# A gated Hawk and HGRN2 decoder block: smaller descriptor scratch, more kept weight pieces, and a changed order of groups

## Chip, cores and metric

The kernel runs on all 8 NeuronCores of one Trainium2 chip, two sequences of the batch of 16 on each core. The cores don't exchange data. The metric is the device time of the slowest core in microseconds, median of several runs.

## What is computed

```python
h = rms_norm(x, norm_g)
z = h @ w_in                                   # 1024 -> 8 x 1024 columns
xa, ga, q, f_pre, i_in, gb, gm = split(z)
# branch A: conv of width 4, then a gated linear recurrence, then a gate
xa = causal_depthwise_conv(xa, conv_w, conv_b)
ya = rg_lru(xa, ...) * silu(ga)                # h_t = a_t h_{t-1} + sqrt(1-a_t^2) i_t x_t
out_a = ya @ proj_a
# branch B: HGRN2, 8 heads of 128, in chunks
f = lb + (1 - lb) * sigmoid(f_pre); k = 1 - f; qh = silu(q)
o = hgrn2_chunked(qh, k, i_in, log(f))         # S_t = diag(f_t) S_{t-1} + k_t v_t^T; o_t = S_t^T q_t
out_b = (rms_norm(o, hg_norm_g) * silu(gb)) @ proj_b
# merge
g_a, g_b = split(sigmoid(gm + b_merge))
x = x + (g_a * out_a + g_b * out_b) @ w_out
return rms_norm(x, final_norm_g)
```

Batch 16, sequence 2048, model width 1024, float32 in and out.

## The kernel before

A core's 4096 rows are cut into 8 tiles of 512 (tiles 0 to 3 are one sequence, 4 to 7 the other). All weights are cut into 88 pieces of 128 x 1024 values (`PIECES`): eight for each of xa, q, f, ga, gb, gma, gmb, pa, pb (one piece feeds one group of 8 matmuls of 512 columns), and eight each for i and wo (four of them feed a group). A piece comes from HBM in float32 through a casting DMA of the POOL queue (L630, or L622 for a kept piece), 512 KB to read and 256 KB to write. In the tile that `PLAN` gives to the piece, its bf16 form is written back to HBM (`wbf`, L633), and from the next tile on it is read from there over the SP queue (L628). 14 slots WS hold pieces in use; the first `RESIDENT` pieces of a list stay in buffers WR of their own for the whole run.

A tile has four phases (`c` counts phases; `c // 4` is the tile), and in each phase two of the eight heads (a pair) go through the chain. Within a phase the list S has the q and f groups of the pair, the ga and gb groups of the pair before, and gate groups; the list N, behind it, has the xa groups of the next pair and, by phase, groups of the tile before: pa in phase 0, pb (the branch-B projection) in phases 1 and 2, wo (the output) in phases 2 and 3. i groups stand in N too. In tile 0 there is no tile before, so N has none of pa, pb, wo.

The program is written as operations at places in time (`at(place, ...)`). They are emitted in the order of the places; a list scheduler (`Prog.arrange`) with a cost for each operation then sets the order on each engine. Emission order holds for the large matmul groups (chain "dense"), for the matmuls of the block-diagonal gates (chain "rb"), for weight loads (chain "load") and for those ACT operations that need a function table (chain "tab"). ACT has two tables in use: one with silu and tanh, one with exp and ln; the change of table is a TABLE_LOAD (shown at L726 or L742).

Large groups take one of four PSUM banks (PS0 to PS3, pool "d"). q leaves its bank by ACT with silu (L726, tile QT), f by ACT with tanh (L736, tile SS), ga, gb and the gates by ACT too, xa by an ACT copy (L672, no table needed), and i, pa, pb and wo by VectorE (DVE). `q_group` and `f_group` have a second way, for the pairs listed in RAWQ and RAWF: DVE copies the bank to an SBUF buffer (a BB or SS buffer; each ring has three), and ACT applies its function from there. `decay_unit` and `decay_exp` make KT (keys) and the scaled QT from SS in the exp and ln table (L742 to L763). `bd_unit` has the block-diagonal gates: two matmuls through one bank (L688, L691) with a tanh each on ACT (L689, L692), and `lru_unit` the recurrence.

Attention (`att_a`, `att_b`, `att_c`) needs KT transposed. For tiles below `DT` PE transposes it in four pieces (L803) and ACT copies it out of PSUM (L804); from tile DT on a DMA transpose is issued by ACT (L806). The normalised output ONB goes the same two ways: L863, or L868. L828 reads the transposed keys, L843 and L845 make the output; POOL makes the reciprocal root of the norms (L537, L538).

pb ends in two DVE operations on GB (L880, L881); the wo groups (L648 with GB) read all eight pieces of GB, their eighth matmul the last one.

Of the kernel before, what the change touches and what calls it, by code (L numbers as in the profile page):

```python
# [18 lines left out]
LRU_C = 8.0  # L19
HG_SCALE = 128.0 ** -0.5  # L20
NSLOT = 14
RESIDENT = 8
XLAT = 8000.0
DT = 5
GATES0 = (4, 4, 4, 4)
I1_FIRST = 2
LAST_X = [(NTILES - 1, 2), (NTILES - 1, 3)]
RAWQ = []
RAWF = []
FIRST_GATES = [("gma", 0, e) for e in range(8)] + [("gmb", 0, e) for e in range(8)]  # L30
AB = 3000.0
BD0 = 0.43
LOOK = 14
FB = 90000.0
LN_HALF = -0.6931471805599453

# [15 lines left out]
PIECES = [(n, m) for n in FM for m in range(8)] + [(n, e) for n in TM for e in range(8)]  # L52
PIDX = {ne: k for k, ne in enumerate(PIECES)}
NP = len(PIECES)
RESIDENT_PIECES = [PIDX["i", e] for e in range(4)] + [PIDX["wo", e] for e in range(RESIDENT - 4)]
PLAN = (3, 3, 0, 4, 2, 4, 3, 1, 4, 2, 3, 4, 3, 4, 2, 3)
STORE = {k: PLAN[n % len(PLAN)] for n, k in enumerate(k for k in range(NP) if k not in RESIDENT_PIECES)}

# [347 lines left out]


def build_nc():
    nc = bass.Bass("TRN2", target_bir_lowering=False)
    dram = {}  # L410
    dram["x"] = nc.dram_tensor("x", [NB * SEQ, D], F32, kind="ExternalInput").ap()
    dram["xt"] = nc.dram_tensor("xt", [NTILES, 128, NCH, TT], F32, kind="ExternalInput").ap()
    dram["wpk"] = nc.dram_tensor("wpk", [NP, 128, 1024], F32, kind="ExternalInput").ap()
    dram["rg_wx"] = nc.dram_tensor("rg_wx", [128, 8, 128], F32, kind="ExternalInput").ap()
    dram["rg_wa"] = nc.dram_tensor("rg_wa", [128, 8, 128], F32, kind="ExternalInput").ap()
    dram["params"] = nc.dram_tensor("params", [128, NPAR], F32, kind="ExternalInput").ap()
    dram["fng"] = nc.dram_tensor("fng", [128, D], F32, kind="ExternalInput").ap()
    dram["consts"] = nc.dram_tensor("consts", [128, 256], F32, kind="ExternalInput").ap()
    dram["y"] = nc.dram_tensor("y", [NB * SEQ, D], F32, kind="ExternalOutput").ap()
    dram["wbf"] = nc.dram_tensor("wbf", [NP, 128, 1024], BF16, kind="Internal").ap()  # L420
    _build(nc, dram)
    return nc


def _build(nc, dram):
    from contextlib import ExitStack
    with ExitStack() as es:
# [12 lines left out]
        P = Prog({"d": PS[0:4], "b": PS[4:5], "s": PS[5:8], "w": WS})  # L440
# [4 lines left out]
        FNG = sb("FNG", [128, D], F32)  # L445
# [47 lines left out]
        b_PAR, b_DP, b_FNG = Buf("PAR"), Buf("DP"), Buf("FNG")  # L493
# [10 lines left out]
        s_c = [sem("ld_c%d" % i) for i in range(5)]  # L504
# [470 lines left out]
        def at(time, fn, *args):  # L975
            ev.append((time, len(ev), fn, args))

        def pair(c):
# [2 lines left out]
        at(-3.5, ht_first)  # L981
        at(-0.31, setup_late)
        at(0.17, setup_consts)
        at(1.2, lambda: P.emit("sp", lambda e: e.dma_start(out=FNG[:, :], in_=dram["fng"]), writes=[b_FNG], dma_sem=s_c[1], cost=450.0, nbytes=1 << 19,
                                after=[P.chains["dense"]]))
        for t in range(1, NTILES):
            at(4 * t - 2.4, ht_load, t)
# [1 line left out]
        for c in range(-1, 4 * NTILES + 4):  # L989
            t, ph = c // 4, c % 4  # L990
            cur, prev, nxt = pair(c), pair(c - 1), pair(c + 1)
# [13 lines left out]
                S += [(gm_group, name, tt, 4 * (ph % 2) + e) for e in range(4)]  # L1005
            elif tt == NTILES - 1 and ph == 0:
                S += [(gm_group, name, tt, e) for e in range(8)]
            N += [(xa_group,) + a for a in nxt]
            before, here, after = 0 <= t - 1, 0 <= t < NTILES, t + 1 < NTILES
            if ph == 0 and before:  # L1010
                N += [(pa_group, t - 1, e) for e in range(8)]
# [5 lines left out]
                N += [(pb_group, t - 1, e) for e in range(4)]  # L1017
            early = 0 if t == NTILES - 1 else 4
            if ph == 2 and before:
                N += [(pb_group, t - 1, e) for e in range(4, 8)] + [(wo_group, t - 1, e // 2, e % 2) for e in range(early)]  # L1020
            if ph == 3 and before:
                N = [(wo_group, t - 1, e // 2, e % 2) for e in range(early, 8)] + N
            if ph == 3 and here and after or c == 0:
# [3 lines left out]
            for n, g in enumerate(N):  # L1027
                at(c + 0.55 + 0.45 * n / len(N), *g)
            for n, a in enumerate(cur):
                at(c + BD0 + 0.05 * n, bd_unit, *a)  # L1030
                at(c + 0.56 + 0.02 * n, decay_unit, *a)
                at(c + 0.60 + 0.02 * n, lru_unit, *a)
                at(c + 0.64 + 0.02 * n, decay_exp, *a)
# [80 lines left out]
```

How the kernel before makes its waits and increments, by code:

```python
        def run(e, engobj):  # L355
            waited = {}
            for op in self.ops[e]:
                need = {}
                for d in op.deps:
                    sem, val, _ = d.sig
                    if need.get(id(sem), (None, 0))[1] < val:
                        need[id(sem)] = (sem, val)
                for k, (sem, val) in need.items():
                    if waited.get(k, 0) >= val:
                        continue
                    engobj.wait_ge(sem, val)
                    waited[k] = val
                ins = op.fn(engobj)
                if op.sig is not None:
                    ins.then_inc(op.sig[0], op.sig[2])
            if e == "sp":
                for sem, val in finals.values():
                    engobj.wait_ge(sem, val)
```

## Time and profile before

| | |
|---|---|
| time, median of 3 runs | 1399.94 us (1398.71 to 1399.99) |
| profiled execution, span of the slowest core | 1393.5 us (cores: 1389.1 to 1393.5) |
| PE busy | 1345.7 us, 97%, 7138 matmuls |
| DVE busy | 1059.1 us, 76% |
| ACT busy | 926.2 us, 66% |
| POOL busy | 411.2 us, 30% |
| HBM | 301.91 MB read, 37.75 MB written |

Busy times are those of the slowest core's profiled execution; its span runs from the first to the last instruction and leaves out what lies around the program. Matmuls are pipelined, so PE's busy time counts a matmul until its result has drained while the next one runs already.

### The profile page before, as it was taken

How to read it: one execution, taken by the hardware profiler on the slowest of the kernel's cores; microseconds unless marked ns; L12 is line 12 of the kernel's file. 1: busy time of each engine (PE TensorE's matmuls, PEld its weight loads, DVE VectorE, ACT ScalarE, POOL GpSimd, SP SyncE). 2: the span in 40 equal slices, each digit the busy share in tenths (PEclk: the TensorE clock that was granted, in tenths of full speed). 3: DMA queues.
4: the chain of work that ended last, by engine and by line, in shares of the span. 5: the costliest groups of instructions: out<-in, count | busy, mean ns of one | idle time of the engine just before them, and what ended most of it. 6: DMA issues, size and time to landing. Idle time of an engine off the chain costs nothing.

```text
span 1393.5 us, 25712 instructions; the slowest of 8 cores (1389.1 to 1393.5 us)
## 1 busy us (share of the span) xinstructions
PE 1345.7 (97%) x7138; PEld 647.0 (46%) x7138; DVE 1059.1 (76%) x1928; ACT 926.2 (66%) x1649; POOL 411.2 (30%) x761
## 2 busy tenths in 40 slices
PE   6988999999999999999999999999999999999997
PEld 2434454444444444444444444444444444444443
DVE  5767788777878777797767987778887777788555
ACT  4777778766677666777666776666767666577632
POOL 4333344434543333322222331222211212110201
PEclk9999999999999999999999999999999999999999
DMA  9999899999999999997999847796577666665471
GB/s 172 178 197 191 118 134 183 172 207 179 190 203 178 217 179 213 201 212 203 217 223 210 257 139 226 169 247 180 143 208 188 187 192 187 169 185 145 122 218 61
DMA packets 146923, 257.74 MB, mean 185 GB/s; under 512 B 39648, under 2 KB 39776, under 8 KB 145888
## 3 DMA queue, kind: packets, MB, share of 16 engines
q0 software_dynamic: 46368, 89.94, 42.9%
q1 hardware_dynamic: 74304, 159.86, 37.7%
q10 hardware_dynamic: 26112, 6.30, 2.6%
q8 instruction: 62, 1.02, 0.3%
q14 instruction: 77, 0.63, 0.2%
HBM read 301.91 MB, written 37.75 MB: 244 GB/s over the span
## 4 chain that ended last, share of the span: by engine, by line
PE 87%; DMA 5%; ACT 3%; issue 2%; DVE 1%; POOL 1%; ACTq 0%; SPq 0%; POOLq 0%; DVEq 0%
PE PS L640 66%; PE PS L648 14%; DMA WS<-wpk 2%; DMA WR<-wpk 2%; PE PS L845 1%; PE PS L810 1%; PE PS L843 1%; PE PS L828 1%; PE PS L688 1%; PE PS L691 1%; PE PS L803 1%; PE PS L863 1%; ACT BB L742 0%; PE PS L598 0%; DMA XR<-x 0%
## 5 line engine op out<-in xcount | busy, mean ns | idle before, releaser
L640 PE MATMUL PS<-HT,WS 128*128 128x512 bf16 x3584 | 842.8, 381 | 9.7 <-ACT QT L726 4.9
L640 PEld LDWEIGHTS PS<-HT,WS 128*128 128x128 bf16 x3584 | 347.9, 98 | 396.0 <-issue 23.8
L630 POOL DMA_DIRECT2D WS<-wpk x305 | 167.3, 551 | 406.2 <-PE PS L640 264.5
L677 DVE SCALAR_TENSOR_TENSOR XC<-XA,PAR,XC 128x512 f32<-128x512 f32 x192 | 142.0, 742 | 1.6 <-DVE XC L677 0.5
L640 PE MATMUL PS<-SGB,WS 128*128 128x512 bf16 x512 | 114.6, 379 | 0.0
L640 PE MATMUL PS<-SG,WS 128*128 128x512 bf16 x512 | 113.6, 379 | 0.0
L537 POOL TENSOR_SCALAR SMALL<-SMALL 128x4 f32<-128x4 f32 (+1 forms) x101 | 30.1, 298 | 274.6 <-DVE SMALL L850 185.8
L538 POOL TENSOR_TENSOR SMALL<-SMALL,NHALF 128x4 f32<-128x4 f32 (+1 forms) x101 | 103.6, 1026 | 12.3
L833 ACT ACTIVATE SBF<-ST,G 128x128 bf16<-128x128 f32 x192 | 76.2, 397 | 21.5 <-DVE ST L837 16.7
L811 DVE TENSOR_TENSOR ATT<-PS,MSK 128x512 bf16<-128x512 f32 x64 | 43.3, 687 | 60.0 <-PE PS L810 47.2
L743 DVE TENSOR_TENSOR_SCAN BB<-KEEP,BB 128x512 f32<-128x512 bf16 x64 | 77.5, 1215 | 4.4 <-ACT BB L742 4.4
L783 ACT ACTIVATE SGB<-PS 128x512 bf16<-128x512 f32 x64 | 38.1, 596 | 64.1 <-PE PS L640 61.4
L778 ACT ACTIVATE SG<-PS 128x512 bf16<-128x512 f32 x64 | 38.2, 597 | 59.5 <-PE PS L640 57.3
L864 DVE SCALAR_TENSOR_TENSOR SGB<-PS,PAR,SGB 128x512 bf16<-128x512 bf16 x40 | 29.4, 746 | 62.8 <-PE PS L863 60.3
L640 PEld LDWEIGHTS PS<-SGB,WS 128*128 128x128 bf16 x512 | 49.6, 98 | 57.3
L640 PEld LDWEIGHTS PS<-SG,WS 128*128 128x128 bf16 x512 | 49.5, 98 | 56.5
L837 DVE SCALAR_TENSOR_TENSOR ST<-ST,G,PS 128x128 f32<-128x128 f32 x128 | 43.7, 341 | 32.9 <-ACT SBF L833 32.3
L648 PE MATMUL PS<-WR,GB 128*128 128x512 bf16 x256 | 62.8, 379 | 5.5 <-DVE BREF L744 3.5
L689 ACT ACTIVATE GI<-PS,DP 128x512 f32<-128x512 f32 x64 | 44.0, 687 | 32.4 <-PE PS L688 32.1
L788 ACT ACTIVATE GA<-PS,DP 128x512 bf16<-128x512 f32 x64 | 43.7, 684 | 32.0 <-PE PS L640 25.2
L648 PE MATMUL PS<-WS,GB 128*128 128x512 bf16 x256 | 62.4, 379 | 0.0
L709 DVE TENSOR_TENSOR_SCAN MM<-AA,HST,XC 128x512 f32<-128x512 f32 x48 | 61.0, 1275 | 0.9
(136 smaller groups left out, 2261.2 us busy)
## 6 DMA issues: line engine op xcount, KB each, us to landing
WS<-wbf SPq DMA_DIRECT2D x335, 256.0 KB, 4.0
WS<-wpk POOLq DMA_DIRECT2D x305, 256.0 KB, 10.2
XR<-x SPq DMA_DIRECT2D x58, 512.0 KB, 9.3
wbf<-WS SPq DMA_DIRECT2D x80, 256.0 KB, 7.9
y<-XR SPq DMA_DIRECT2D x30, 512.0 KB, 5.7
HT<-xt POOLq DMA_DIRECT2D x7, 1024.0 KB, 12.7
WR<-wpk POOLq DMA_DIRECT2D x8, 256.0 KB, 21.4
GA<-xt SPq DMA_DIRECT2D x2, 512.0 KB, 6.9
```

What stands on the lines that cost most here:

```text
L538: pool(lambda e: e.tensor_tensor(SMALL[:, c0:c0 + w], SMALL[:, c0:c0 + w], NHALF[:, 0:w], ALU.pow), [bs, b_NH], [bs], 160.0 + 220.0 * w, b ...
L630: P.emit("pool", lambda e: e.dma_start(out=W.phys[:, :], in_=dram["wpk"][k]), [], [W], dma_sem=s_ws[1], cost=560.0, nbytes=1 << 19, after= ...
L640: P.emit("pe", lambda e, k=k: e.matmul(ps.f32, W.phys[:, k * 128:(k + 1) * 128], src(k), start=(k == 0), stop=(k == 7)), [W] + src_bufs(k) ...
L648: P.emit("pe", lambda e, V=W[k // 2], k=k: e.matmul(ps.f32, src(k), V.phys[:, (k % 2) * 512:(k % 2 + 1) * 512], start=(k == 0), stop=(k == ...
L677: dve(lambda e, k=k: e.scalar_tensor_tensor(C[:, :], X[:, k:k + TT], par(P_CW + 8 * k + m), C[:, :], ALU.mult, ALU.add), [bX, bC, b_PAR], ...
L689: act(lambda e, ps=ps: e.activation(I[:, :], ps.f32, AF.Tanh, bias=dp(72 + m), scale=0.5), [ps, b_DP], [bI], 590.0, T_SILU)
L709: dve(lambda e: e.tensor_tensor_scan(M[:, :], A[:, :], X[:, :], HST[:, m:m + 1], ALU.mult, ALU.add), [bA, bX, b_HST[m]], [bM], 1200.0)
L743: dve(lambda e: e.tensor_tensor_scan(B[:, :], KEEP[:, :], B[:, :], 0.0, ALU.mult, ALU.add), [bB, b_KEEP], [bB], 1130.0)
L788: act(lambda e: e.activation(G[:, m, :], ps.f32, AF.Tanh, bias=dp(c + m), scale=0.5), [ps, b_DP], [bG[m]], 590.0, T_SILU)
L811: dve(lambda e: e.tensor_tensor(T[:, :, :], pa.f32.rearrange("p (h t) -> p h t", h=4), MSK[:, :].unsqueeze(1).to_broadcast([128, 4, 128]), ...
L833: act(lambda e, n=n, cur=cur: e.activation(SB[:, n, :], cur, AF.Copy, scale=G3[:, m, n:n + 1]), [bcur, b_G3[m]], [bSB], 292.0, bias=AB)
L837: dve(lambda e, n=n, cur=cur, dst=dst: e.scalar_tensor_tensor(dst, cur, G3[:, m, n:n + 1], pk.f32[:, CS[n]], ALU.mult, ALU.add), [pk, bcur ...
```

## The change

The scratch in which descriptors for POOL's DMAs are made is set to 4096 bytes of each partition (before: the default, 16384). Six more weight pieces stay in SBUF: 14 instead of 8; the kept ones are now i 0 to 3, all eight of wo, and i 4 and 5. The write-back tile of the pieces that are left over follows from their place in the list and so changes for i 6 and i 7. The xa groups, which stood first in N, stand in phase 2 behind the pb groups and ahead of the wo groups (in tile 0 behind the i groups). In the last phase of the last tile the block-diagonal units are placed at 0.30 and 0.35 of the phase instead of 0.43 and 0.48. In tile 0 the q and f groups of pairs 2 to 7 take the way over a DVE copy. The final norm's gain is loaded at place 4.2, in tile 1, instead of 1.2. DMA transposes begin in tile 4 instead of 5.

```diff
@@ -19,18 +19,20 @@
-RESIDENT = 8
+RESIDENT = 14
 XLAT = 8000.0
-DT = 5
+DT = 4
...
-RAWQ = []
-RAWF = []
+RAWQ = [(0, m) for m in range(2, 8)]
+RAWF = [(0, m) for m in range(2, 8)]
...
 BD0 = 0.43
+BD1 = 0.3
 LOOK = 14
+FNG_AT = 4.2
...
-RESIDENT_PIECES = [PIDX["i", e] for e in range(4)] + [PIDX["wo", e] for e in range(RESIDENT - 4)]
+RESIDENT_PIECES = [PIDX[p] for p in ([("i", e) for e in range(4)] + [("wo", e) for e in range(8)] + [("i", e) for e in range(4, 8)])[:RESIDENT]]
...
-    nc = bass.Bass("TRN2", target_bir_lowering=False)
+    nc = bass.Bass("TRN2", target_bir_lowering=False, dynamic_dma_scratch_size=4096)
...
-        at(1.2, lambda: P.emit("sp", lambda e: e.dma_start(out=FNG[:, :], in_=dram["fng"]), writes=[b_FNG], dma_sem=s_c[1], cost=450.0, nbytes=1 << 19,
+        at(FNG_AT, lambda: P.emit("sp", lambda e: e.dma_start(out=FNG[:, :], in_=dram["fng"]), writes=[b_FNG], dma_sem=s_c[1], cost=450.0, nbytes=1 << 19,
                                 after=[P.chains["dense"]]))
...
-            N += [(xa_group,) + a for a in nxt]
+            X = [(xa_group,) + a for a in nxt]
+            N += X if ph != 2 else []
...
             if ph == 2 and before:
-                N += [(pb_group, t - 1, e) for e in range(4, 8)] + [(wo_group, t - 1, e // 2, e % 2) for e in range(early)]
+                N += [(pb_group, t - 1, e) for e in range(4, 8)] + X + [(wo_group, t - 1, e // 2, e % 2) for e in range(early)]
+            elif ph == 2:
+                N += X
...
-                at(c + BD0 + 0.05 * n, bd_unit, *a)
+                at(c + (BD1 if c == final else BD0) + 0.05 * n, bd_unit, *a)
```

## Rows read from the trace of the kernel before

**Rows 1.** The page, engines: busy us (share of the span) xinstructions.

```profile
PE 1345.7 (97%) x7138; PEld 647.0 (46%) x7138; DVE 1059.1 (76%) x1928; ACT 926.2 (66%) x1649; POOL 411.2 (30%) x761
```

**Rows 2.** Waits of PE: line, what it waited for, us, times, longest.

```profile
PE PS L803 <- DVE KT L763: 8.3, 3, 4.2
```

**Rows 3.** Groups by line: shapes xcount | busy us, mean ns | idle before, releasers.

```profile
L648 PE MATMUL PS<-WR,GB 128*128 128x512 bf16 x256 | 62.8, 379 | 5.5 <-DVE BREF L744 3.5 <-DVE GB L881 2.0
...
L774 DVE CAST VV<-PS 128x512 bf16<-128x512 f32 x64 | 43.4, 678 | 0.5 <-PE PS L648 0.2
...
L828 PE MATMUL PS<-VV,KTT 128*128 128x128 bf16 x240 | 28.8, 221 | 0.0
...
L804 ACT ACTIVATE KTT<-PS 128x512 bf16<-128x512 bf16 x40 | 23.9, 598 | 33.3 <-PE PS L810 26.4 <-PE PS L803 6.8
```

**Rows 4.** Timeline of PE, tile 5: start us, us, line, xcount [idle before <-releaser].

```profile
946.21 0.38 PE L648 MATMUL PS<-WR,GB 128*128 128x512 bf16 x1 [0.84 <-DVE BREF L744]
946.43 1.89 PE L648 MATMUL PS<-WS,GB 128*128 128x512 bf16 x8
```

**Rows 5.** Windows: length, each engine's busy us (instructions), PE clock, DMA share, GB/s.

```profile
100.00:150.00 50.00, 45.00 (x240) 21.64 (x239) 34.49 (x65) 32.38 (x59) 16.20 (x34) 0.93 0.97 176
150.00:200.00 50.00, 49.87 (x272) 23.96 (x271) 43.38 (x83) 40.69 (x73) 24.31 (x45) 1.00 0.91 126
```

**Rows 6.** Timeline of PE in tile 0, columns as in rows 4.

```profile
92.09 0.38 PE L803 MATMUL PS<-IDB,KT 128*128 128x128 bf16 x4 [4.17 <-DVE KT L763]
...
112.72 0.59 PE L640 MATMUL PS<-HT,WS 128*128 128x512 bf16 x2 [1.24 <-DMA WS<-wpk]
...
123.13 3.62 PE L640 MATMUL PS<-HT,WS 128*128 128x512 bf16 x16
126.58 0.61 PE L863 MATMUL PS<-IDB,ONB 128*128 128x128 bf16 x8
...
132.87 0.38 PE L803 MATMUL PS<-IDB,KT 128*128 128x128 bf16 x4 [2.01 <-DVE KT L763]
...
135.20 5.28 PE L640 MATMUL PS<-HT,WS 128*128 128x512 bf16 x12 [1.73 <-ACT QT L726]
```

**Rows 7.** Timeline of PE, last tile.

```profile
1324.24 0.38 PE L810 MATMUL PS<-QT,KT 128*128 128x128 bf16 x4 [1.96 <-DVE KT L763]
1326.62 3.57 PE L640 MATMUL PS<-HT,WS 128*128 128x512 bf16 x8 [1.99 <-DVE XR L895]
```

**Rows 8.** Timeline of ACT, changes of the function table in tile 0 and at the end.

```profile
81.30 1.28 ACT L742 ACT_TABLE_LOAD   x1
...
122.08 1.28 ACT L742 ACT_TABLE_LOAD   x1
...
133.16 1.28 ACT L726 ACT_TABLE_LOAD   x1
...
1311.03 1.28 ACT L742 ACT_TABLE_LOAD   x1
...
1325.60 1.28 ACT L788 ACT_TABLE_LOAD   x1 [0.85 <-issue]
```

**Rows 9.** Tile KTT: the DMA transposes' issue (ns min/median/max) and landing.

```profile
L806 ACTq DMA_TRANSPOSE KTT<-KT x24: 1204/1207/2645, 867.6 to 1327.2; - x24
...
DMA to landing us min/median/max: 2.4/4.3/13.6
```

**Rows 10.** Loads from wbf, L628: landing at 700 to 760, then 860 to 925 us.

```profile
DMA to landing us min/median/max: 3.8/13.8/23.3
...
DMA to landing us min/median/max: 2.5/5.0/11.7
```

**Rows 11.** The chain that ended last, 80 to 125 us: start, us, what.

```profile
84.56 28.03 DMA WS<-wpk
```

**Rows 12.** The page, DMA queues: packets, MB, share of 16 engines (POOL's queue).

```profile
q0 software_dynamic: 46368, 89.94, 42.9%
```

**Rows 13.** Line L630, the one load issued at 102.2 us.

```profile
DMA to landing us min/median/max: 19.2/19.2/19.2
```

## The prediction

> **What bounds the kernel now.** I read the page's engine line first: TensorE (PE) is busy for 97% of the span and nothing else is near it [rows 1]. So time comes from two places only: matmuls that are taken out, and stretches in which PE stands still or runs at the lower clock. The list of waits says for whom PE stands still: for the key tile KT of the attention [rows 2], for ScalarE's (ACT's) exit of a q group [rows 6], and at the first output group of a tile for the DVE sum GB [rows 3]. The windows show where: the stretch from 100 to 150 us has 45.0 of 50 us busy at a mean clock of 0.93, the next one 49.9 at 1.00 [rows 5]. The timeline of PE then gives single gaps: two places in tile 0 [rows 6], one near the end [rows 7], and one of about a microsecond in tiles 1 to 6 [rows 4]. The reader is to see that these are phase boundaries. ACT changes its function table to exp and ln there, works through the decay of a pair of heads, and only then returns to the table with which it empties the four PSUM banks of the projections: 122.08 to 133.16 us at one of them, 11.1 us [rows 8]. PE fills the four banks in 4 x 1.73 us (a matmul starts every (1.89 - 0.38) / 7 = 0.216 us, a group has eight [rows 4]) and then stands.
>
> **The sum is made against the profiled execution.** Its span is 1393.5 us; the median of the runs is 1399.9 us, so 6.4 us lie around it, and I carry them over.
>
> **DMA transposes from tile 4.** Tile 4 has 8 heads with 4 + 4 transposes on PE. Eight of them take 0.61 us with the drain of the last, so one costs (0.61 - 0.22) / 7 = 0.056 us [rows 6], and 64 cost 3.6 us, all on PE's path. ACT loses 8 copies of 0.6 us and gains 16 DMA issues of 1.21 us on its queue [rows 3, 9], 19.4 against 4.8 us in a tile of four phases; behind them wait its PSUM exits. Tiles 5 to 7 carry that already without a wait of PE that tile 3 lacks, so nothing for it. The transposes themselves take 2.4 us at best, 4.3 median, 13.6 at worst [rows 9], and the key-value matmuls L828, which read the result, never waited [rows 3]. Tile 4 has more traffic: its loads from wbf take 23.3 us at worst around 700 to 760 us, in tile 5 11.7 us [rows 10]. Scaled by that, one transpose could take 27 us, 13.6 more than has been seen to be hidden. I take no stall (the median is far inside) and keep +13.6 as the bound. **-3.6 us.** The Trainium skill (page "DMA: Bandwidth & Descriptors", section "Queues, rings and completion order") says that each DMA engine goes round the queues that have work, packet by packet. With three busy queues a transpose would then take at most 3 x 2.4 = 7.2 us; the 13.6 of the trace is above that, so the measurement decides and the bound stands; by the rule alone it would be nothing.
>
> **Groups reordered at branch ends.** In tiles 1 to 6 the first output group follows the last branch-B group at once, and its eighth matmul waits for the sum of that last piece: 5.5 us in all in six waits [rows 3], one of 0.84 us shown [rows 4]. The two xa groups now stand between, 2 x 1.73 = 3.5 us of PE work, longer than the mean wait of 0.92 us. What moves with an xa group: its weight load on the POOL or SP queue (in order with the others), the ACT copy, four DVE steps of the convolution and the POOL copies of its halo. All are needed only in the next phase, 0.68 of a phase of 40.8 us later (81.30 to 122.08 [rows 8]), and DVE gets the branch-B exits sooner for it. One thing speaks against: the two ACT copies, 0.6 us each by the nearest row [rows 3], now fall into the exp and ln batch and may end it 1.2 us later, in seven tiles 8.3 us if PE waited for every one. In tiles 1 to 6 four output groups that DVE empties follow and cover it. **-5.5 us**, from 0 to -5.5, and +8.3 kept.
>
> **Raw q and f in tile 0.** DVE copies the PSUM bank to SBUF (12 copies, 0.68 us by the nearest copy of that shape, L774 [rows 3], 8.2 us of DVE) and ACT applies its function later, so banks come free while ACT is in the other table. There are two stalls. *The first*, around 88 to 96 us, has 8.3 - 2.0 = 6.3 us of idle [rows 2, 6]. I hold that most of it can't be won: a load issued at 84.56 landed at 112.59, and PE waited for it although it had stood still before [rows 6, 11]. The DMA engines are at a share of 0.97 even in the window from 100 us on [rows 5], so a PE that had not stood would only have waited longer for this load. What shortens the stretch is less traffic ahead of it: the final-norm gain, 512 KB, moves from tile 0 to tile 1. The POOL queue's 315 loads of 512 KB of HBM and seven of 2 MB count as 343 units and took 42.9% of the span, 1.74 us each [rows 12]. So 1.7 us. *The second*, at 130.5 to 135.2 us: 2.01 + 1.73 us idle, and 12 matmuls in 5.28 us at half clock where 12 x 0.216 + 0.16 = 2.8 would do, 2.5 us [rows 6]: 6.2 us. By then the loads are early (one issued at 102.20 lands 19.2 us later, at 121.4 [rows 13], while its group starts at 123.1 [rows 6]). But of the four banks only two come free early: BB and SS have three buffers, so the second raw q waits for the end of exp and the second raw f for KT of the pair before. PE gets two more groups, 3.5 us, out of 6.2. I take 1.5 + 3.5. **-5.0 us**, from 0 to -1.7 - 1.7 - 6.2 = -9.6 (the second 1.7 is what PE is behind that load at 121.4 when it starts at 123.1).
>
> **The gate matmuls earlier in the last phase.** At the end ACT starts its batch at 1311.03 and is back at 1325.60 [rows 8], because the tanh exits of the two block-diagonal units come in the order of the program after the projection exits. PE stands 1.96 + 1.99 us, and 8 matmuls then take 3.57 us instead of 1.9: 1.7 us [rows 7], 5.6 in all. The units move by 0.13 of a phase, 5.3 us, enough for nearly all. **-4.5 us**, from 0 to -5.6.
>
> **Six more pieces kept.** By the plan list POOL loads fall by 19, loads from wbf by 23, stores by 6, which is 19 x 1.74 = 33 us and more of DMA time. PE waits for weights only in tile 0, where every piece must be loaded once anyway, so **0**, at best -2 from scattered waits.
>
> **4 KB of scratch.** The rows show no limit; the longest load, 28.03 us at 1.74 us each, means some 16 in flight [rows 11, 12]. I take 0. The Trainium skill (same page, sections "Terms" and "The descriptor swizzle") gives 16 bytes to a descriptor and nine per engine and direction to such a transfer. The trace agrees on the nine: 46368 packets for 322 DMAs on 16 engines [rows 12]. 4096 bytes would be 256 descriptors, 28 loads by that estimate, and 16 fit.
>
> **Sum.** -3.6 - 5.5 - 5.0 - 4.5 = -18.6: a span of 1374.9 and a time of 1381.3 us.
>
> **The rivals.** (a) *The scratch binds, slower.* If the old scratch held just the 16 loads seen, the new one holds 4, and POOL, which works in order, waits 1.74 us for a landing at every issue. Its norm steps (L537, L538) then stand behind some ten loads, 17 us late at a boundary, PE behind them; with two boundaries in tile 0 that is +34: about 1415. It decides from the point at which fewer than 16 fit. Against it: nothing in the trace shows a POOL issue that waits for a landing. Chance 0.06. (b) *Tile 4's transposes land late*: +13.6, 1394.9. For it: the traffic [rows 10]; against it: L828 never waited. 0.10. (c) *The raw copies and the early gates do nothing*, because DVE, which makes KT, is the bound at those boundaries, or the list scheduler lays the new order so that the stalls move: only -3.6 - 5.5 remain, 1390.8. For it: KT is the releaser in the longest waits [rows 2]. 0.12. (d) *The xa copies lengthen the batch*: 1381.3 + 5.5 + 8.3 = 1395.1. 0.06. The forecast has the remaining 0.66.
>
> **How the numbers follow.** The best case has all terms in full, -3.6 - 5.5 - 9.6 - 5.6 - 2 = -26.3, 1373.6, and a little less for gaps too small to list: 1371.5. The upper end takes in (c): 1391.5. Outside stay (a), (b) and (d), just over 0.2, part of them within the range when they come in half. A measurement here can tell about 0.2% from no change, that is 1397.1 to 1402.7. (a) is slower; (b) and (d) can fall short of 1397.1 or pass it, also together with (c). Faster 0.86, same 0.06, slower 0.08.
>
> **What would show it.** DT: 128 matmuls each at the lines of the two transposes instead of 160, 32 DMA transposes of each kind, no idle before L828 in tile 4. Reorder: no DVE wait at the first output group. Tile 0: the first stall turns into waits for WS<-wpk and the second shrinks by more than half; no stretch at half clock after 130 us. End: ACT's last exp and ln batch starts near 1305 us less the time won before. Scratch: POOL's issues stay near 0.55 us. I am wrong if PE waits at L828 or for POOL, if tile 0 keeps its gaps, or if new gaps of over 1 us appear at the other phase boundaries.

## The result, and the profile after

| | before | after |
|---|---|---|
| time, median | 1399.4 us | 1392.9 us |
| ratio of after to before, 95% interval | | 0.9946 (0.9928 to 0.9963) |
| profiled execution, slowest core | 1393.5 us | 1391.3 us |
| its other cores | 1389.1 us and more | 1374.4 us and more |

The change makes the kernel faster by 0.54%, 6.6 us, where 18.6 were forecast, and the time lies 1.4 us above the upper end of the range. In the executions listed with their spans the time is the slowest core's span and 1.5 to 2.3 us. (In two of the runs below, a_ld4 and a_plan5, cores 0 to 3 had a lower granted clock in every execution, 0.96 to 0.97 in the profiled ones, of the kernel before as well; their times are read on cores 4 to 7 alone.) Lines of the changed kernel are two higher than those of before, L642 for L640 (in the kernels with moved instructions four, L644).

The spans of the cores come first. Before, they lay within 4.4 us of each other; now two cores are done 17 us ahead of the slowest:

```profile
core 3: 1391.3 us, clock 0.988
...
core 5: 1374.7 us, clock 0.993
core 6: 1374.4 us, clock 0.995
core 7: 1382.2 us, clock 0.990
```

Cores 5 and 6 end where the forecast put the slowest (1374.9), in part by luck, as shown further down. The page of core 3 answers [rows 1, 3]: PE's busy time falls by 4.4 us, no idle time is left ahead of the output groups (L650, 5.5 us before), POOL's issue stays at 0.55 us, and 13.4 us of idle time of the projections for q exits are there (4.9 on the profiled core before).

```profile
PE 1341.3 (96%) x7074; PEld 642.4 (46%) x7074; DVE 1062.6 (76%) x1940; ACT 918.7 (66%) x1641; POOL 414.7 (30%) x742
...
L642 PE MATMUL PS<-HT,WS 128*128 128x512 bf16 x3584 | 840.9, 382 | 26.2 <-ACT QT L728 13.4
...
L632 POOL DMA_DIRECT2D WS<-wpk x280 | 153.9, 553 | 364.1 <-PE PS L642 247.0
...
L650 PE MATMUL PS<-WR,GB 128*128 128x512 bf16 x512 | 116.6, 379 | 0.0
```

The timeline of PE on core 3 has nearly all of that wait in one piece, in tile 4. From 751 us, while PE stands, to 764.7 the granted clock is 0.50 (1.2 GHz); 5.9 us of that lie behind the wait and slow 14 matmuls. On cores 0 to 7 this wait is 11.8, 9.5, 10.3, 12.2, 5.9, 0, 0 and 7.7 us.

```profile
758.70 7.63 PE L642 MATMUL PS<-HT,WS 128*128 128x512 bf16 x21 [12.17 <-ACT QT L728]
```

ACT, which should have emptied the bank, was itself waiting, for a row of x that it squares for the norm of tile 5. The second q exit (757.98) and the transposes of KT stand behind that Square (L595) in ACT's order:

```profile
740.89 0.59 ACT L738 ACTIVATE SS<-PS 128x512 f32<-128x512 f32 x1
756.92 1.06 ACT L595 ACTIVATE JNK<-XR 128x1024 bf16<-128x1024 f32 x1 [15.44 <-DMA XR<-x]
757.16 1.21 ACTq L808 DMA_TRANSPOSE KTT<-KT  x1
757.89 0.19 ACT L595 ACTIVATION_READ_ACCUMULATOR JNK<-XR 128x1 f32 x1
757.98 0.58 ACT L728 ACTIVATE QT<-PS 128x512 bf16<-128x512 f32 x1
```

Why is the row late? First SP, in order too, stands 11.2 us before the last of three stores of weight pieces (L635), because its piece has not landed, and issues the load (L545) only at 738.43, though its buffer was free at 729.9 (the first Square of that batch ends there). Then the load takes 18.41 us, as the chain of waits shows:

```profile
723.50 14.78 SPq L635 DMA_DIRECT2D wbf<-WS  x3
738.43 0.85 SPq L545 DMA_DIRECT2D XR<-x  x1
```

```profile
738.43 18.41 DMA XR<-x
756.84 0.02 issue
756.92 0.07 ACT JNK L595
```

On core 6 the load is issued at 730.33 and lands 8.8 us later. The DMA view of 720 to 741 us (busy tenths and GB/s in 40 slices, then the queues: packets, MB, share of 16 engines) shows the difference, first core 3, then core 6. On core 3 the rate falls to 40 to 90 GB/s from 727 us on, for 8 us, while a transpose of ONB (issued at 721.60) and HT's load (723.04) are under way, and the packets of the transposes (queue q10) have a share of 64.1% for 0.16 MB, on core 6 5.5% for 0.18 MB. The shares of core 3 add up to over 100%, so packets of different queues overlap on an engine.

```profile
GB/s 265 199 289 289 226 234 152 133 258 341 351 279 136 121 41 78 85 53 60 60 52 68 44 80 44 40 68 41 66 90 168 245 318 244 184 145 208 210 194 129
...
q0 software_dynamic: 451, 1.47, 84.4%
q10 hardware_dynamic: 667, 0.16, 64.1%
q1 hardware_dynamic: 906, 1.64, 27.9%
```

```profile
GB/s 109 109 94 105 168 215 328 317 271 193 70 160 191 234 234 230 257 137 261 254 269 140 246 242 328 324 269 312 293 320 347 331 369 205 174 196 214 152 65 94
...
q0 software_dynamic: 651, 1.98, 55.2%
q1 hardware_dynamic: 1076, 2.43, 39.3%
q10 hardware_dynamic: 748, 0.18, 5.5%
```

The trace records every DMA packet with its time. On core 3 in tile 4 the 2 KB packets of POOL's queue took 0.17 us in the median and up to 6.6, and 4-byte packets of the transposes' queue up to 14.4. The 4-byte packets hold none of the transposed values: 64 transposes of 128 KB are just the 32768 packets of 256 bytes of that queue, and the others, 32 to a transpose, come on top. Between 720 and 741 us the 4-byte packets have 50% of the engines' time, the packets of 256 bytes 4.9% (5.3% on core 6). So the 64.1% are mostly packets that stay open, and the trace doesn't say for what. I call a packet slow that took over 2.5 us, and count them in tile 4, 690 to 765 us, on cores 0 to 7 (the two instruction queues, q8 and q14, left out). Before: 0, 0, 1, 0, 0, 0, 0, 0. After: 69, 51, 52, 101, 37, 0, 0, 39. The spans follow this count in the main: the two cores with none are the two without the wait, and end at 1374; the one with most is the slowest.

### The profile page after: what moved, and what is told of

The parts are those of the page before. It is cut to its first block, busy times and chain, and to the rows that moved or that the text cites. A ratio compares the mean times of both kernels' runs of the same rounds, so it can differ in the third digit from the quotient of the medians.

```text
span 1391.3 us, 25445 instructions; the slowest of 8 cores (1374.4 to 1391.3 us)
## 1 busy us (share of the span) xinstructions
PE 1341.3 (96%) x7074; PEld 642.4 (46%) x7074; DVE 1062.6 (76%) x1940; ACT 918.7 (66%) x1641; POOL 414.7 (30%) x742
## 4 chain that ended last, share of the span: by engine, by line
PE 86%; DMA 7%; ACT 2%; issue 2%; DVE 1%; POOL 1%; ACTq 1%; POOLq 0%; DVEq 0%; SPq 0%
PE PS L642 65%; PE PS L650 14%; DMA WS<-wpk 2%; DMA WR<-wpk 2%; DMA XR<-x 1%; DMA KTT<-KT 1%; PE PS L847 1%; PE PS L845 1%; PE PS L830 1%; PE PS L693 1%; PE PS L812 1%; PE PS L690 1%; POOL WS L632 1%; PE PS L805 0%; PE PS L600 0%
## 5 line engine op out<-in xcount | busy, mean ns | idle before, releaser
L642 PE MATMUL PS<-HT,WS 128*128 128x512 bf16 x3584 | 840.9, 382 | 26.2 <-ACT QT L728 13.4
L642 PEld LDWEIGHTS PS<-HT,WS 128*128 128x128 bf16 x3584 | 347.9, 98 | 417.3 <-issue 43.6
L632 POOL DMA_DIRECT2D WS<-wpk x280 | 153.9, 553 | 364.1 <-PE PS L642 247.0
L539 POOL TENSOR_SCALAR SMALL<-SMALL 128x4 f32<-128x4 f32 (+1 forms) x101 | 33.1, 328 | 328.6 <-DVE SMALL L852 213.9
L642 PE MATMUL PS<-SGB,WS 128*128 128x512 bf16 x512 | 117.3, 379 | 0.0
L650 PE MATMUL PS<-WR,GB 128*128 128x512 bf16 x512 | 116.6, 379 | 0.0
L642 PE MATMUL PS<-SG,WS 128*128 128x512 bf16 x512 | 113.8, 379 | 0.0
L540 POOL TENSOR_TENSOR SMALL<-SMALL,NHALF 128x4 f32<-128x4 f32 (+1 forms) x101 | 109.9, 1088 | 12.0 <-POOL SMALL L539 0.4
L650 PE MATMUL PS<-WR,HT 128*128 128x512 bf16 x384 | 90.1, 379 | 1.0 <-DMA WR<-wpk 1.0
L650 PEld LDWEIGHTS PS<-WR,GB 128*128 128x128 bf16 x512 | 49.3, 98 | 57.6 <-issue 0.4
L642 PEld LDWEIGHTS PS<-SGB,WS 128*128 128x128 bf16 x512 | 49.2, 98 | 57.3
L642 PEld LDWEIGHTS PS<-SG,WS 128*128 128x128 bf16 x512 | 49.4, 98 | 56.5
## 6 DMA issues: line engine op xcount, KB each, us to landing
WS<-wpk POOLq DMA_DIRECT2D x280, 256.0 KB, 11.2
```

The source lines that it names most:

```text
L540: pool(lambda e: e.tensor_tensor(SMALL[:, c0:c0 + w], SMALL[:, c0:c0 + w], NHALF[:, 0:w], ALU.pow), [bs, b_NH], [bs], 160.0 + 220.0 * w, b ...
L632: P.emit("pool", lambda e: e.dma_start(out=W.phys[:, :], in_=dram["wpk"][k]), [], [W], dma_sem=s_ws[1], cost=560.0, nbytes=1 << 19, after= ...
L642: P.emit("pe", lambda e, k=k: e.matmul(ps.f32, W.phys[:, k * 128:(k + 1) * 128], src(k), start=(k == 0), stop=(k == 7)), [W] + src_bufs(k) ...
L650: P.emit("pe", lambda e, V=W[k // 2], k=k: e.matmul(ps.f32, src(k), V.phys[:, (k % 2) * 512:(k % 2 + 1) * 512], start=(k == 0), stop=(k == ...
```

## The experiments

**Tile 4's transposes, undone and done alone.** Theory A: they slow down all DMA traffic of tile 4. Rival B: another part of the change does.

```diff
-DT = 4
+DT = 5
```

> The changed kernel with tile 4's transposes back on TensorE (DMA transposes from tile 5, as before), everything else as changed. Theory A (the 16 DMA transposes of tile 4 slow down all DMA traffic there, a row of x lands late, and ACT, in order, holds up PE's bank exits): the gap of 12.3 us near 746 us on the slowest core goes, no core has a gap of over 2 us in tile 4, DMA packets of over 2.5 us in 690 to 760 us fall from dozens to a few, and PE gets the 3.6 us of the transposes back: the spans of all cores near 1374.4 + 3.6 = 1378, the time about 1384. Rival B (the late x row comes from another part of the change, such as the kept pieces, the new group order or the moved load of the gain, and the transposes only stand by): the gap stays, 1392.9 + 3.6 = 1396.

Measured: **1381.1 us, ratio 0.9857 (0.983 to 0.9884)**, no slow packet in tile 4 on any core, no gap, spans of 1374.5 to 1379.5. The other way round, the kernel before with DT = 4 alone:

> The kernel before with one part of the change alone: DMA transposes from tile 4. Theory A: DMA packets of over 2.5 us appear in tile 4 as in the changed kernel, and a gap of 5 to 13 us on most cores near 745 us (the Square of the late x row stands three exits further back on ACT's queue here, so it may be shorter); 1399.4 - 3.6 + 5 to 13 = 1401 to 1409. Rival B: no slow packets, no gap, 1399.4 - 3.6 = 1395.8.

Measured: 1405.6 us, ratio 1.0039 (1.0024 to 1.0054): slower, with 58, 50, 28 and 31 slow packets on cores 2, 3, 6 and 7 and none on the others. Theory A holds for the slow packets and for the total, and B falls: this part alone costs some 5 us on the kernel before and 11.8 on the changed one. The gap of 5 to 13 us on most cores didn't come on the kernel before: on cores 2, 3 and 6 PE waits 1.6 to 3.3 us at a time, for weights from wbf, for transposes and for an SG exit.

**Casting loads, or stores?** In tile 4 POOL's queue still loads and casts 23 pieces of fp32 weights, and SP stores these 23 as bf16. Without both (they are stored a tile earlier):

```diff
-PLAN = (3, 3, 0, 4, 2, 4, 3, 1, 4, 2, 3, 4, 3, 4, 2, 3)
+PLAN = (3, 3, 0, 3, 2, 3, 3, 1, 3, 2, 3, 3, 3, 3, 2, 3)
```

> The changed kernel with no fp32 weight load left in tile 4: the store plan's 4s are 3s, so that the 23 pieces that POOL's queue still loaded and cast in tile 4 are read from wbf, and 23 more are stored in tile 3. The transposes of tile 4 stay. Theory A1 (transposes are slowed, and slow everything, by the casting loads of POOL's queue beside them): no slow packets in tile 4 apart from those beside the load of HT, no gap, about 1381. Theory A2 (transposes do this beside any heavy traffic): the slow packets stay; the Square of the late row stands ahead of the first q exit here, so the gap is as long or longer, 1392 to 1396.

Measured: 1390.1 us, 0.9921 (0.9902 to 0.994). The slow packets are gone (0, 0, 0, 1, 0, 5, 0, 0), and with them the gap of tile 4. A gap of the same kind stands in tile 3 instead, on all cores (4.4 to 7.5 us), without a DMA transpose or a slow packet in that tile: the row of x comes late and its Square holds up ACT. On core 3 SP stands at the stores that were added there and issues the load 1.0 us after its buffer is free; the load itself takes 17.54 us (9.7 in a_dt5, issued at the same place). So a late row needs no slow packet: 23 more stores in the tile did it here. Timelines of ACT and PE, core 3:

```profile
578.61 1.06 ACT L595 ACTIVATE JNK<-XR 128x1024 bf16<-128x1024 f32 x1 [8.89 <-DMA XR<-x]
...
581.81 10.51 PE L642 MATMUL PS<-HT,WS 128*128 128x512 bf16 x35 [7.38 <-ACT QT L728]
```

Next the casting loads stay and only the stores go (every 4 of the list is a 9, a tile that never comes, so these pieces are cast in tiles 4 to 7):

```diff
-PLAN = (3, 3, 0, 4, 2, 4, 3, 1, 4, 2, 3, 4, 3, 4, 2, 3)
+PLAN = (3, 3, 0, 9, 2, 9, 3, 1, 9, 2, 3, 9, 3, 9, 2, 3)
```

> The changed kernel in which the 23 pieces that were loaded with a cast and stored as bf16 in tile 4 are never stored: tile 4 keeps its 23 casting loads and loses its stores, and tiles 5 to 7 have 23 casting loads each in place of reads from wbf. Theory A1 (transposes beside casting loads): the slow packets stay in tile 4 and appear in tiles 5, 6 and 7 as well (dozens of over 2.5 us on some cores), with gaps there: 1393 or more. Theory A3 (transposes beside the stores of weights): no slow packets in any tile, no gap of over 2 us near 746 us, 1378 to 1385.

Measured: **1379.2 us, 0.9848 (0.9828 to 0.9868), the lowest median of all, ahead of both kernels** (the interval overlaps that of a_dt5). Slow packets 0, 1, 10, 0, 12, 0, 0, 0, no gap in tile 4, all cores within 1371.7 and 1375.6. Casting loads beside transposes cost no gap then, in tiles 5 to 7 either, though up to 12 slow packets on a core are left. Two runs asked whether it is the stores as such or the amount of traffic, and whether the slow packets follow the stores. The first (on top of the 9s) has a read from wbf of 864 of 1024 columns in the place of each store, the second the stores in tile 5 (each 4 of the list a 5):

```diff
+                if tile == 4 and st == 9:
+                    j = next(q for q in STORE if STORE[q] == 2)
+                    U, bU, u = r_DUM.take()
+                    P.emit("sp", lambda e: e.dma_start(out=U[:, :], in_=dram["wbf"][j, :, 0:864]), [W, b_WBF[j]], [bU], dma_sem=s_dum[u], cost=450.0, nbytes=290000)
```

> As a_nostore4 (1379.2 us, no slow packets), but where tile 4 stored a piece, after the landing of its casting load and on SP's queue, it now reads as much (864 of the 1024 columns) from wbf into a spare tile. Theory A3 (the transposes are slow beside stores): no slow packets, no gap of over 2 us near 746 us, 1378 to 1382. Theory A4 (they are slow beside that much traffic of any direction): dozens of slow packets in tile 4 and gaps of 4 us or more there, 1385 to 1393.

```diff
-PLAN = (3, 3, 0, 4, 2, 4, 3, 1, 4, 2, 3, 4, 3, 4, 2, 3)
+PLAN = (3, 3, 0, 5, 2, 5, 3, 1, 5, 2, 3, 5, 3, 5, 2, 3)
```

> The changed kernel with the 23 stores of tile 4 put off to tile 5: the pieces are loaded with a cast in tiles 4 and 5 and stored in tile 5. Theory A3 or A4 (what tile 4 adds in stores beside the transposes makes packets slow): the slow packets move from tile 4 (690 to 760 us) to tile 5 (860 to 930 us), and so does a gap, there at the boundary near 912 us: 1385 to 1395. Rival (tile 4 is special for another reason): the slow packets and the gap stay in tile 4, or there are none in tile 5 and the time is near 1379.

In tile 4 the first has 3, 4 and 23 slow packets on cores 0 to 2 and none on the others; the second has none on any core, neither in tile 4 nor in tile 5 (860 to 935 us), where its stores now stand beside transposes and casting loads. Spans of cores 4 to 7 over all listed executions were 1370 to 1389 in the first and 1367 to 1390 in the second, so small gaps remain in some. Medians of the time, 1419.9 and 1417.5 us beside 1434.7 for the kernel before, say nothing here. So the stores don't take the slow packets along, the rival of the second run has the trace for it, and reads of nearly the same size in their place (theory A4) leave 23 on one core: that it must be stores isn't shown. The changed kernel itself was not profiled beside these two. What is shown: over 30 slow packets on a core came only with DMA transposes, stores and casting loads together in tile 4. What is **open**: why tile 4, and what in the DMA engines it is.

**The way from slow packets to PE.** A kernel with the plan of the changed one, in which two instructions are moved afterwards, the load (first four lines) and the Square (last three), then each of the two alone:

```diff
+        load, square = live["row", 5, 3]
+        L = P.ops["sp"]
+        n = L.index(load)
+        L.insert(n - 1, L.pop(n))
+        L = P.ops["act"]
+        n = L.index(square)
+        L.insert(n + 6, L.pop(n))
```

> The changed kernel with two instructions moved by hand after planning, and every other instruction of every engine in its place: on SP's queue the load of the fourth x row for tile 5 goes ahead of one store of a weight piece, for whose cast load SP waited; on ACT's queue the Square of that row goes behind both pairs of q and f exits, both transposes and both SG exits. Theory A with the way through SP's and ACT's order: the slow DMA packets of tile 4 stay, the gap near 746 us goes (no PE gap of over 2 us between 735 and 765 us on any core), and all cores finish as the undisturbed ones of the changed kernel did, near 1374.4 to 1378: the time is 1376 to 1380. Rival C (the slow packets reach PE by another way as soon as this one is shut): a gap of 4 us or more remains in tile 4, 1385 to 1391.

> As a_mvboth, with only the load moved on SP's queue. If the late issue of the load (8.5 us behind the free buffer on the slowest core) is what makes the row late, the gap near 746 us shrinks from 12 to 0 to 4 us: 1378 to 1383. If the row's landing time (18.4 us on that core) would do it alone, the gap stays at 5 us or more: 1385 to 1390.

> As a_mvboth, with only the Square moved on ACT's queue. The row lands as late as in the changed kernel (15 us after ACT came to its Square there), but six instructions of some 7 us now stand ahead of it: a gap of 1 to 5 us is left near 754 us on the cores that had 12, 1379 to 1385. If ACT's order has no part in it, the gap stays: 1393.

Measured: 1386.6 (0.9898, 0.9883 to 0.9914), 1388.1 (0.9911) and 1386.5 us (0.9895). About half of what A expected, and C holds for the rest. By the ratios the Square alone brings 7.1 us, both together 6.7, the load alone 4.9. With the load moved alone, core 1 (71 slow packets) still waits for the q exit behind the Square, so the landing time does it without the late issue; with both moved, core 2 (51 slow packets) waits for weights instead. PE timelines of these two, one line of the first kernel and two of the second:

```profile
753.28 9.81 PE L644 MATMUL PS<-HT,WS 128*128 128x512 bf16 x35 [5.27 <-ACT QT L730]
```

```profile
748.08 6.83 PE L644 MATMUL PS<-HT,WS 128*128 128x512 bf16 x23 [2.62 <-DMA WS<-wbf]
...
759.10 4.85 PE L644 MATMUL PS<-HT,WS 128*128 128x512 bf16 x11 [4.19 <-DMA WS<-wbf]
```

So the Square in ACT's order is the first way, and costs 12.2 us on the slowest core of the changed kernel, where the weights cost 6.8 on core 2 here. Two runs tried the same by the planner, one with a fourth buffer for x rows, one with a longer landing time for them:

```diff
-RESIDENT = 14
+RESIDENT = 12
-        r_XR = ring("XR", 3, [128, D], F32)
+        r_XR = ring("XR", 4, [128, D], F32)
```

> The changed kernel with four buffers for rows of x in place of three, paid for with two kept pieces fewer (12 in place of 14). With it the four rows of the next tile's norm are loaded before ACT's exp and ln batch, and no Square of a row stands between the exits behind it. Theory A with ACT's order as the way to PE: the slow packets in tile 4 stay (dozens over 2.5 us between 690 and 760 us), but ACT no longer waits for x, and all cores finish as the two undisturbed ones did, 1374.4 + 6.4 = 1381. Rival C (the slow traffic reaches PE by another way, such as weights read back from wbf, which land up to 23.5 us late): a gap of some 5 to 10 us in tile 4 remains, 1386 to 1392.

```diff
-lat=XLAT if tile < 4 else 2000.0
+lat=XLAT if tile < 4 else 24000.0 if tile < 6 else 2000.0
```

> The changed kernel with the transposes of tile 4 left as DMAs; only the planner is told that the x rows loaded for tiles 4 and 5 take 24 us to land (2 us before). It then puts the load of the fourth row ahead of four stores on SP's queue instead of behind them, and its Square on ACT's queue behind both q exits, both transposes and one SG exit instead of ahead of the second q exit. Theory A with ACT's order as the way to PE: the slow DMA packets of tile 4 stay, the gap of 12.3 us near 746 us shrinks to under 2 us, and the time is 1392.9 less 12 to 15 = 1378 to 1381. Rival C (the slow traffic reaches PE through weights or transposes in any case): a gap of 4 us or more in tile 4 remains, 1385 or more.

Measured: 1391.4 (0.9932) and 1403.4 us (1.0006). In both the wait for the q exit at 746 us is gone, as A had it, and in both other gaps are open: in the first waits for weights from wbf of 1.5 to 4.0 us in tile 4, and for DVE's part of the norm (PE at L600, 2 to 3 us) in later tiles. In the second the key-value matmuls come earlier and wait for the transposes, in tiles 4, 5 and 6 (PE, core 3):

```profile
705.12 0.38 PE L830 MATMUL PS<-VV,KTT 128*128 128x128 bf16 x4 [3.30 <-DMA KTT<-KT]
...
917.98 0.59 PE L830 MATMUL PS<-VV,KTT 128*128 128x128 bf16 x4 [4.23 <-DMA KTT<-KT]
...
1091.47 0.59 PE L830 MATMUL PS<-VV,KTT 128*128 128x128 bf16 x4 [5.74 <-DMA KTT<-KT]
```

As tests of the total they are inconclusive: a new plan changes more than it was meant to, and the slow packets that were to stay are fewer (at most 27 and 13 on a core). With transposes from tile 3 on:

```diff
-DT = 4
+DT = 3
```

> The changed kernel with DMA transposes from tile 3 on. Tile 3 has 50 casting weight loads on POOL's queue against 23 in tile 4. Theory A1 (transposes beside casting loads make single DMA packets hang): slow packets of over 2.5 us appear in tile 3 too (520 to 690 us), as many or more than in tile 4, and the boundary near 577 us gets a gap of its own; TensorE saves another 3.6 us, and the time is 1392.9 - 3.6 + 7 to 12 = 1396 to 1401. Rival (tile 4 is special, because the heavy stores and the load of HT meet there): no slow packets in tile 3, 1392.9 - 3.6 = 1389.

Measured: 1394.2 us, 0.9944 (0.9924 to 0.9965), between the two. The slow packets in tile 3 are few (from 520 to 690 us at most 19, on core 3), against the theory of the casting loads. They speak against stores as the whole cause too: by the plan tile 3 stores 27 pieces beside its transposes and tile 4 only 23. The gaps there (core 3) are waits of the key-value matmuls for transposes of 2.5 and 4.8 us.

**The other parts, each undone on a_dt5 (1381.1 us, 0.9857).** First the old place of the xa groups:

```diff
-            X = [(xa_group,) + a for a in nxt]
-            N += X if ph != 2 else []
+            N += [(xa_group,) + a for a in nxt]
```

(and X gone from phase 2). Then four lists and numbers, each in a kernel of its own:

```diff
-RAWQ = [(0, m) for m in range(2, 8)]
-RAWF = [(0, m) for m in range(2, 8)]
+RAWQ = []
+RAWF = []
...
-BD1 = 0.3
+BD1 = 0.43
...
-RESIDENT = 14
+RESIDENT = 8
...
-FNG_AT = 4.2
+FNG_AT = 1.2
```

> The changed kernel with tile 4's transposes on TensorE (a_dt5, 1381.1 us) and the two xa groups back in front of the last branch-B groups, as in the kernel before. My term for the new order was -5.5 us: the first output group of tiles 1 to 6 waits for the DVE sum again, about 0.9 us each, and the time is 1386 to 1387. If the xa copies in ACT's batch had cost something (rival d of the prediction), less comes back: 1381 to 1383. If the order also kept the exits clear in another place, more: over 1388.

> As a_dt5 (1381.1 us), but without the raw copies of q and f in tile 0 (ACT takes both from PSUM again). My term was -3.5 us for them, from the second stall alone: 1384.6. The trace of the changed kernel still has a wait of 3.7 us in that stall (PE for the DVE copy BB of a q group, the copy standing behind other DVE work), so the rival is that the copies only moved the stall: 1381 to 1382, with a first stall of some 4 us at the KT tile in place of waits for WS<-wpk.

> As a_dt5 (1381.1 us), with the block-diagonal units of the last phase back at 0.43 of a phase. My term was -4.5 us (0 to -5.6): the two gaps of about 2 us and the half clock at the last boundary come back, 1385.6. Rival: the last tile's other order (part of the reorder) had already moved them, 1381 to 1382.

> As a_dt5 (1381.1 us), with 8 kept pieces in place of 14, still with the 4 KB scratch. My term for the six more pieces was 0: 1381. Rival E (POOL's and SP's queues are relieved by them and x rows and weights land earlier at the boundaries of tiles 3 and 4): a gap of several us at a boundary in tiles 2 to 4 on some cores, over 1384. POOL issues stay at 0.55 us whatever the number of loads if 4 KB hold all loads in flight.

> As a_dt5 (1381.1 us), with the load of the final norm's gain back in tile 0. My term for the move was -1.5 us (one 512 KB load less ahead of the weights PE waits for): 1382.6, with the waits for WS<-wpk in tile 0 longer by 1.5 us. Rival: nothing, 1381.1, since the sum of the losses from 75 to 150 us in the run without raw copies is no smaller than before.

| undone | time, us | ratio to before, 95% interval | against a_dt5 | forecast |
|---|---|---|---|---|
| order of groups | 1389.0 | 0.9913 (0.9898 to 0.9928) | +7.9 | +5.5 |
| raw q and f | 1383.2 | 0.9872 (0.9855 to 0.989) | +2.1 | +3.5 |
| early gates | 1386.4 | 0.9901 (0.9886 to 0.9916) | +5.3 | +4.5 |
| six more pieces | 1387.9 | 0.9913 (0.9899 to 0.9927) | +6.9 | 0 |
| load of the gain | 1382.5 | 0.9874 (0.9855 to 0.9892) | +1.4 | +1.5 |

They sum to 23.6 where all together brought 19.6 (1400.7 to 1381.1 on one chip): each undo is a new plan, and the raw copies and the gain's load share a stall. The intervals of these two overlap that of a_dt5 (0.983 to 0.9884), so their +2.1 and +1.4 can't be told from nothing by the times; the other three can.

Where each part's time lies can be read from the starts of the matmuls. Let the time lost be that by which a matmul's start is later than 0.216 us (512 columns) or 0.055 us (128) after the start of the one before, as a mean of the eight cores of the profiled execution. More than a_dt5, the old order of groups loses 8.2 us, 7.0 of them at the six boundaries with output groups; late gates 5.3, all at the last boundary; eight kept pieces 6.2, 4.7 of them from 1250 to 1350 us; no raw copies 2.0 (3.6 more from 50 to 150 us, less elsewhere); the gain's load in tile 0 only 0.3 (1.8 more from 50 to 150 us). And the changed kernel loses 10.4, 9.2 of them from 700 to 800 us, in tile 4.

The order: 5.4 us of idle time are back ahead of the output groups. The early gates: the last boundary is back with its two gaps (PE, core 0), 7.5 us lost from 1300 to 1325 us, 1.1 with the gates early.

```profile
L650 PE MATMUL PS<-WR,GB 128*128 128x512 bf16 x512 | 117.8, 379 | 5.4 <-DVE BREF L746 3.5 <-DVE GB L883 1.9
```

```profile
1317.46 0.38 PE L812 MATMUL PS<-QT,KT 128*128 128x128 bf16 x4 [2.51 <-DVE KT L765]
1319.84 3.57 PE L642 MATMUL PS<-HT,WS 128*128 128x512 bf16 x8 [1.99 <-DVE XR L897]
```

The six pieces: with 8 kept, six weight reads, an x row and the last two transposes are issued together at 1312 to 1318 us, and a transpose there lands after 11.2 us. With 14 kept that is 4.7 at most. PE stands for the difference, at the end where nothing covers it (core 0 of the run with 8 kept; PE, then the landing times of the transposes at 1255 to 1350 us):

```profile
1325.32 0.33 PE L830 MATMUL PS<-VV,KTT 128*128 128x128 bf16 x3 [4.45 <-DMA KTT<-KT]
```

```profile
DMA to landing us min/median/max: 2.6/6.3/11.2
```

**The scratch alone**, on the kernel before:

```diff
-    nc = bass.Bass("TRN2", target_bir_lowering=False)
+    nc = bass.Bass("TRN2", target_bir_lowering=False, dynamic_dma_scratch_size=4096)
```

> The kernel before with the descriptor scratch cut to 4 KB and nothing else. My term was 0: the same time as before within 0.2%, POOL's issues at 0.55 us. Rival a of the prediction (the ring binds): POOL waits for landings at its issues in tile 0, PE behind it, +34 us, about 1434.

Measured: 1398.2 us, 0.9982 (0.997 to 0.9993), POOL's issue 0.55 us. Nothing that can be told from no change at 0.2%.

## Why the prediction missed

**DMA transposes from tile 4: the step that failed, and the cause of the miss.** The saving of 3.6 us on PE is there: 128 matmuls stand at each of the two lines, and from a_dt5 to the changed kernel the mean span of the eight cores rises by 6.8 us (1376.9 to 1383.7) while the lost starts rise by 10.4. On cores 5 and 6 nothing takes it back. The step that failed is "I take no stall (the median is far inside)". I looked for the price at the transposes' own readers, and there it is 1.1 us (core 3), so the argument that "L828 never waited" was nearly right and beside the point. What was late was other traffic: the transposes slowed the traffic beside them, and the first reader to run dry stood on ACT's queue ahead of the bank exits. Measured, the part is worth 1392.9 - 1381.1 = +11.8 us in place of -3.6 (12.5 by the ratios, each to the kernel before beside it). Rival (b) put +13.6 on this part and 1394.9 on the kernel, at a chance of 0.10. It had the place, and the transposes did land late; but its size was taken from a landing time of transposes, and the loss came from a row of x and ACT's order, so that the sizes agree is luck. The median of [rows 9], taken in tiles 5 to 7, where no weight is stored by the plan, was no evidence for tile 4, and a stretch in which weight reads already took 23.3 us [rows 10] deserved more than 0.10.

The rule of the Trainium skill that I weighed (page "DMA: Bandwidth & Descriptors", section "Queues, rings and completion order", a turn for each queue packet by packet) led me to an estimate of at most 7.2 us for a transpose, with every turn as long as any other. The trace of the changed kernel does not agree with that estimate: 22.9 us for one on core 3, with single packets of up to 14.4 us. The rule counts packets and says nothing of what one packet takes; whether the queues take turns no run here shows.

**What lies around the span.** I carried 6.4 us over. In 48 listed executions of the kernel before 1.49 to 1.65 us lie around the slowest core's span, which was 1396.2 to 1404.7: the profiled one, 1393.5, was shorter than all of these. The sum should have stood on a span of some 1398. The forecast of the time would be the same (1398 + 1.5 is as good as 1393.5 + 6.4), but not that of the span: on that base it is 1379.4 for the slowest core, and that cores 5 and 6 met the 1374.9 is luck, made of a base 4.5 us too short and of other parts that brought more than forecast.

**Reorder: right, and low.** No wait of DVE is left at the first output group, as written; undone, it costs 7.9 us, not 5.5. The term was mis-sized because idle time counts from the end of the matmul before, 0.38 us after its start, while the next could have started after 0.216: each of the six waits costs 0.16 us more than its idle time. Rival (d), the xa copies in ACT's batch, does not show: the boundaries of tiles 1 to 3 have one gap of 1 us in the changed kernel, near 201 us, where PE waits for KT; it is there with the old order of groups too and gone without the raw copies, so it is a price of those.

**Raw q and f, and the gain: half right.** The first stall did turn, in the main, into a wait for WS<-wpk (4.01 us on core 3), beside two of 1.18 and 1.53 us for exits. That the gain's load is worth its 1.5 isn't shown: +1.4 in the time is within the noise, and the lost starts of the whole run differ by 0.3. The second stall was to shrink by more than half. It did not, as the PE timeline of core 3 shows beside [rows 6]: two waits of 2.01 and 1.73 us are now one of 3.73, and a stretch at half clock behind it stays (7 matmuls in 3.13 us, 12 in 5.28 before).

```profile
110.01 0.58 PE L642 MATMUL PS<-HT,WS 128*128 128x512 bf16 x1 [4.01 <-DMA WS<-wpk]
...
129.71 3.62 PE L642 MATMUL PS<-HT,WS 128*128 128x512 bf16 x16
137.05 3.13 PE L642 MATMUL PS<-HT,WS 128*128 128x512 bf16 x7 [3.73 <-DVE BB L725]
```

The releaser is the copy itself. The second raw q needs a BB buffer that an exp still reads until 136.11, the limit of three buffers that I had written down and then priced too low; DVE's own earlier work lasts as long, so which of the two held it (it starts at 136.21) the trace doesn't tell. From 75 to 150 us PE loses 15.0 us of starts in a_dt5 and 18.0 before: 3.0 for this part where the forecast had 5.0.

**Gates earlier: right.** 5.3 us by the undo, 4.5 forecast; [rows 7] have 1.96 and 1.99 us of idle time, the changed kernel one gap of 0.93 there.

**Six more pieces: wrong by 6.9 us, to the good.** I looked for waits for weights and found them only in tile 0. The reads compete with transposes and x rows that nobody waited for before; once the gates were early, the last transposes ended the wait, and fewer reads beside them became the gain: the six cores with such a wait of over 2 us with 8 kept have none with 14.

**Scratch: right.** So the terms other than the transposes gave 19.6 us where 15.0 were forecast, and the transposes took some 12 of them back. Had tile 4's traffic left them alone, the time would have been between 1377.5 (1381.1 less 3.6, an estimate) and the 1379.2 of the run without stores, 2 to 4 us below the forecast.

## What to carry to other kernels

Before work is moved to DMA, price the traffic that is already there, and look at who else reads late when it slows down, not only at the reader of the moved transfer: the first to run dry may be a small load whose consumer stands in order ahead of the bottleneck's exits. Compare the cores of one execution: two without a gap and six with one in the same place say at once that one disturbance is to be found. And hold a single profiled execution against the listed spans before a sum is built on it.

## What was not expected of the hardware

DMA transposes land after 2.4 us at best. In tile 4, beside casting loads and stores of weights, they land after up to 22.9 us, the rate of core 3's 16 DMA engines falls from over 200 to 40 to 90 GB/s for 8 us, and single packets take up to 14.4 us, on some cores and not on others in the same execution. Without those stores (1379.2 us), beside the same casting loads, no gap came of it and at most 12 slow packets. The stores aren't the whole cause: 27 of them beside the transposes of tile 3 gave at most 19 slow packets on a core, and 23 in tile 5 none. In what way they meet in the DMA engines, and why in tile 4, no run here shows.
